# A decoder layer on eight cores: other places for weight loads, packed state products, and a limit on the loads under way

## The chip, the cores and the metric

One Trainium2 chip, eight cores. Every core runs the same program on its own 64 tokens and reads all weights. The metric is the device time of the slowest core, in microseconds (us); the kernel before takes 825.33 us (median of 3 runs, 825.3 to 825.8).

## The reference, cut to what matters

A layer of width 2048 on 512 tokens, in float32: sparse attention and a state-space branch side by side, gated and merged, then cross-attention into 256 memory tokens, then a gated MLP with a short convolution, then a norm.

```python
u = rms_norm(x, norm_mix)
q, k, v, qi, ki, wi, s_in, g_a, g_b = split(u @ w_in)
y_a = sparse_attention(q, k, v, qi, ki, wi, rel_bias)          # top 128 keys of each query
y_b = s5_branch(s_in, ...)                                     # 32 groups, 64 complex states each
z = sigmoid(g_a) * (y_a @ w_branch_a) + sigmoid(g_b) * (y_b @ w_branch_b)
x = x + z @ w_out
x = x + cross_attention(rms_norm(x), rms_norm(mem), w_cross_q, w_cross_kv, w_cross_o)
x = x + conv_ffn(rms_norm(x), w_up, conv_w, conv_b, w_down)
return rms_norm(x, norm_final)
# in s5_branch: the drive B u of every state, an associative scan over time, then C x
```

## The kernel before, in words

**The stream.** All weights lie in one tensor, cut into 257 units in the order of their use (STREAM, lines 112 to 125): s, keys and q, values and ga, gb, m (the memory's keys and values, sixteen units spread between the others), wa, glu, wb, wo, cq, co, up, down. A unit is at most 2048 columns on 128 partitions, 1 MB; an m unit is half of that. SP issues one DMA a unit, in the order ORDER (m units 2.5 units ahead of their use), and each has a place. There are seven places in the ring, and eleven more that open when what lay there is no longer used: two halves of x_area and one of late, three in s5_area (PAST_SLOT, TABLE_SLOT, TURN_SLOT), two late ones (FIRST_LATE), two more in s5_area (FIRST_S5, after gelu_done), one after the memory's work (MEM_SLOT). The units values and m stay in the ring, as their split into a high and a low part is written beside them.

**The plan.** OPENS and open_slots (lines 148 to 160) give the unit from which each place may be used; each unit in ORDER then gets the open place whose last unit is the oldest. BEFORE[u] is the unit that lay there. SP waits until PE has used it (the semaphore units_done; the load itself is line 916), or, for a place's first use, on the semaphore of what frees it (lines 935 to 957): for TURN_SLOT that the states of quarter 1 are ready, for FIRST_S5 on gelu_done, for FIRST_LATE on heads_turned.

```python
for _u in ORDER:
    _slot = min(open_slots(_u), key=lambda s: _last.get(s, -1))
```

SP waits in order: a load whose place is not free holds all behind it. Nothing else limits how many loads are under way.

**PE** goes through the stream unit by unit; feature_unit does one unit of q, ga, gb, wa, wb, memory_unit one m unit, and run and piece those of wo, cq, co, up and down. Between units stand jobs by hand: q_jobs, ga_jobs, gb_jobs, and the loop over wa. Their small products go to two side banks in turn (fill, ended, filled, read, copied); from memory_unit(0) on there is one side bank, as the other holds memory values.

**The state-space branch** is done in four quarters q. s5_turn and s5_past prepare the state from past windows (with POOL); s5_drive(q) multiplies the inputs by B: eight matmuls of 32 rows by 128 columns into two banks, all with rows 32q to 32q + 32. The last one is done in two halves (s5_drive_half) after wa units 0 and 1. ACT copies the banks to bu; DVE does unturn(q), scan(q), turn_back(q), which raises states_ready; PE's s5_out(q) multiplies by C: eight matmuls of 128 rows, 32 output partitions (32q on) and 66 columns; DVE's keep_y(q) adds the result. After keep_y(3) come gelu(0) and gelu(1), which raises gelu_done. A quarter q is the tiles j * 4 + q.

**The memory.** mem_squares(i), mem_low(i) (together memory(i)) and split_memory(k) on DVE, with their other half on ACT, prepare the memory's quarter i and the weight unit m of number k; memory_unit(k) waits for them.

Of the kernel before, what the change touches and what calls it, by code (L numbers as in the profile page):

```python
# [31 lines left out]
P = 128  # L32
D = 2048
T = 512
KD = D // P
# [91 lines left out]
for _u, (_name, _n) in enumerate(STREAM):  # L127
# [25 lines left out]
def open_slots(u):  # L153

    ring = list(range(RING))
    if STREAM[u][0] in ("values", "m"):
        return ring
    more = [s for s in range(RING, len(OPENS)) if u >= OPENS[s] and (s < MEM_SLOT or u < AT["up"] + KD)]
    return more + ring
# [19 lines left out]
def layer(nc, wstream, xt, memt, params, xrows, gfinal, b_re, b_im, c_re, c_im, rel, onehot, strips, out):  # L179
    ctx = ExitStack()  # L180
    with ctx:  # L181
# [183 lines left out]

        def high(u, n=SPLIT):

            return ring_parts[:, SLOT[u], SPLIT:SPLIT + n]

        def low(u, n=SPLIT):  # L370

            return ring_parts[:, SLOT[u], 0:n]
# [4 lines left out]
        def _(pe):  # L377
# [114 lines left out]
            def s5_past(q):  # L492
                def job():
                    pe.wait_ge(sem("s_kept"), QT)
                    for n in range(2):
                        copied(pe, f"powers{q}{n}")
                        b = fill(f"past{q}{n}")
                        for j in range(SB):
                            at = j * P + q * 2 * GC
# [5 lines left out]
            def s5_drive(q):  # L505
                def job():
                    copied(pe, "s_in")
                    r = slice(2 * GC * q, 2 * GC * (q + 1))
                    for n in range(2):
                        copied(pe, ("b_re", "b_im")[n])  # L510
                        b = fill(f"drive{q}{n}")
                        for j in range(SB):
                            ins = mm(b[:, j * P:(j + 1) * P], bbt[r, n, j, :], s_in[r, j, :], True, True)
                        ended(ins, f"drive{q}{n}")
                return job

            def s5_drive_half(q, n):

                r = slice(2 * GC * q, 2 * GC * (q + 1))
                b = fill(f"drive{q}{n}")  # L520
                for j in range(SB):
                    ins = mm(b[:, j * P:(j + 1) * P], bbt[r, n, j, :], s_in[r, j, :], True, True)
                ended(ins, f"drive{q}{n}")

            def s5_out(q):
                def job():
                    pe.wait_ge(sem("states_ready"), q + 1)
                    b = fill(f"y{q}")
                    r = slice(2 * GC * q, 2 * GC * (q + 1))
                    for j in range(SB):  # L530
# [160 lines left out]
            q_jobs = {0: [turn_s], 1: [turn_b], 4: [s5_turn(0)], 5: [s5_past(0)], 6: [s5_drive(0)], 7: [s5_turn(1)], 10: [s5_past(1)],  # L691
# [8 lines left out]
            def ga_ready(j):  # L700
                if j == 0:
                    pe.wait_ge(sem("keys_kept"), 1 + KVH)
                else:
# [3 lines left out]
                       6: [s5_drive(1)], 7: [s5_turn(3)], 12: [s5_past(3)]}  # L707
# [10 lines left out]
            def gb_ready(j):  # L718
                if j == 0:
                    pe.wait_ge(sem("q_kept2"), QUERY_MOVES[2])  # L720
                else:
# [4 lines left out]
                       9: [logits(4)], 10: [turn_prob(3), weigh(2)], 11: [s5_out(1), s5_drive(2)], 12: [logits(5)],  # L726
                       13: [turn_prob(4), weigh(3)], 14: [turn_prob(5)], 15: [weigh(4)]}
# [28 lines left out]
            s5_out(2)()  # L756
# [155 lines left out]
        def _(sp):  # L912
# [16 lines left out]
            for u in LOADS:  # L929
# [40 lines left out]
        def _(dve):  # L970
# [189 lines left out]
            def turns(q):  # L1160
# [4 lines left out]
                def coarse(r):  # L1165
                    return hi[:, 2 * r + 1, q::SB, :].unsqueeze(3).to_broadcast(shape)

                def fine(r):
                    return lo[:, 2 * r + 1, q::SB, :].unsqueeze(2).to_broadcast(shape)
# [29 lines left out]
            def scan(q):  # L1199

                dve.wait_ge(sem("past_done"), q + 1)
                for j in range(SB):
                    mag = s5p[:, 18, SB * j + q:SB * j + q + 1].to_broadcast([P, P])
# [20 lines left out]
            def keep_y(q):  # L1224

                b = filled(dve, f"y{q}")
                r = slice(2 * GC * q, 2 * GC * (q + 1))
                dve.wait_ge(sem("skip_ready"), 1)
                read(plus(y[r, :, :], b[r, 0:SB * WIN].rearrange("p (j t) -> p j t", j=SB), y_in[r, :, :]), f"y{q}")
# [357 lines left out]
        def _(act):  # L1587
# [74 lines left out]
            def s5_drive(q):  # L1662
                for n in range(2):
# [4 lines left out]
                    read(copy(bu[:, n, :, :], b[:, :].rearrange("p (j t) -> p j t", j=SB)), f"drive{q}{n}")  # L1668
# [17 lines left out]
            q_turns = {1: (turn_b, 0), 4: (s5_tables, 0), 5: (s5_past, 0), 6: (s5_drive, 0), 7: (s5_tables, 1), 10: (s5_past, 1),  # L1686
# [24 lines left out]
            def score_dots(n):  # L1711
                b = filled(act, f"dots{n // G}{n % G}")
                if n >= 2:
# [5 lines left out]
                        6: [(s5_drive, 1)], 7: [(s5_tables, 3)], 12: [(s5_past, 3)]}  # L1719
# [89 lines left out]
            split_memory(2)  # L1809
            s5_drive(3)  # L1810
            split_memory(3)
# [88 lines left out]
        def _(pool):  # L1900
# [52 lines left out]
            def powers_of(q):  # L1953
# [3 lines left out]
                def coarse(r):  # L1957
                    return hi[:, 2 * r, q::SB, ::-1].unsqueeze(3).to_broadcast(shape)

                def fine(r):  # L1960
                    return lo[:, 2 * r, q::SB, ::-1].unsqueeze(2).to_broadcast(shape)
# [17 lines left out]
            def past_ends(q):  # L1979
# [5 lines left out]
                def of(a):  # L1985
                    return a[:, :].rearrange("p (j c) -> p j c", c=2 * GC)[:, q::SB, :].unsqueeze(2).to_broadcast(shape)
# [18 lines left out]
            def past(q):  # L2005
# [6 lines left out]
                ar, ai = s5p[:, 19, q::SB], s5p[:, 21, q::SB]  # L2012
                step(nc.gpsimd.tensor_copy(sr, ends[:, 0, :, 0]))
                step(nc.gpsimd.tensor_copy(si, ends[:, 1, :, 0]))
                for m in range(1, PRE + 1):
                    if m == PRE:

                        ar, ai = s5p[:, 14, q::SB], s5p[:, 15, q::SB]
# [26 lines left out]
            def turns(q):  # L2045
# [8 lines left out]
                def coarse(r):  # L2054
                    return hi[:, 2 * r + 1, q::SB, :].unsqueeze(3).to_broadcast(shape)

                def fine(r):
                    return lo[:, 2 * r + 1, q::SB, :].unsqueeze(2).to_broadcast(shape)
# [186 lines left out]
```

## Time and profile before

| | us |
|---|---|
| median of 3 runs (lowest, highest) | 825.33 (825.3, 825.8) |
| the profiled execution, its own time | 826.58 |
| span of its slowest core, 3 | 824.6 |
| spans of the other cores | 812.3 to 821.2 |
| PE busy, core 3 | 746.7 |
| HBM read, core 3 | 254.61 MB, 310 GB/s over the span |

The profile is of one execution on the slowest of its cores. In its second part the span is cut into 40 slices of 20.6 us. PEclk is the granted clock of the matrix engine, PE the busy share of matmuls and PEld that of weight loads. A float32 matmul has two records.

### The profile page before, as it was taken

To read this page: it belongs to the slowest core of one execution; us is meant where nothing else is said; L and a number is where in the kernel's file an instruction comes from. 1 tells how busy PE (TensorE), PEld (TensorE's weight loads), DVE (VectorE), ACT (ScalarE), POOL (GpSimd) and SP (SyncE) were. 2 spreads that over 40 slices of the span, in tenths; PEclk is the share of its full clock that TensorE was granted. 3 is DMA by queue.
4 is the path that set the end of the run, shared out by engine and by line. 5 is a ranking of instruction groups with operands and counts; after the bars stand their busy time and mean duration, and the time that the engine had idled before them with its cause. 6 is when DMAs were issued, how large, how long until landed. Compare 5 with 4: busy or idle time off the path is not lost.

```text
span 824.6 us, 19958 instructions; the slowest of 8 cores (812.3 to 824.6 us)
## 1 busy us (share of the span) xinstructions
PE 746.7 (91%) x9112; PEld 424.2 (51%) x9112; DVE 292.4 (35%) x491; ACT 141.9 (17%) x251; POOL 204.0 (25%) x300
## 2 busy tenths in 40 slices
PE   7999999999899999999979999999999986666664
PEld 6778888588678888844463333333333241111110
DVE  6973246797255776430323012121212032000001
ACT  7731212221032413220112010000000000000001
POOL 0788888953502000000000003030303032000000
PEclk9999999999788888889999999999999999999998
DMA  9959888879996898999998999999999999999995
GB/s 258 323 171 247 277 267 281 280 272 321 339 338 231 304 327 286 336 343 344 335 342 294 334 342 343 341 332 338 346 339 344 329 342 345 341 333 345 344 342 178
DMA packets 42260, 257.21 MB, mean 312 GB/s; under 512 B 4832, under 2 KB 4832, under 8 KB 14400
## 3 DMA queue, kind: packets, MB, share of 16 engines
q1 hardware_dynamic: 40176, 251.37, 90.0%
q10 hardware_dynamic: 2000, 4.57, 2.3%
q8 instruction: 71, 1.16, 0.5%
q14 instruction: 13, 0.11, 0.0%
HBM read 254.61 MB, written 1.18 MB: 310 GB/s over the span
## 4 chain that ended last, share of the span: by engine, by line
PE 43%; DMA 20%; DVE 1%; issue 1%; ACT 0%; DVEq 0%; ACTq 0%
PE bank L400 42%; DMA x_area<-wstream 4%; DMA late<-wstream 4%; DMA keys_area<-wstream 4%; DMA ring<-wstream 4%; DMA s_area<-wstream 4%; PE bank L451 0%; DVE s_area L980 0%; ACT L1593 0%; DVE ring_parts L1023 0%; DVE late L1583 0%; ACT queries L1840 0%; DVE s_rows L986 0%; DVE s_area L983 0%; DVEq L181 0%
## 5 line engine op out<-in xcount | busy, mean ns | idle before, releaser
L1910 POOL TENSOR_TENSOR relu<-queries,par 128x1024 f32<-128x1024 f32 (+1 forms) x6 | 16.3, 2714 | 385.2 <-DVE queries L990 385.2
L1910 POOL TENSOR_TENSOR s_area<-s_area 128x512 f32<-128x512 f32 (+9 forms) x102 | 90.6, 888 | 31.2 <-ACT s_area L1596 23.5
L400 PE MATMUL bank<-ring,acc 128*32 128x512 f32 (+1 forms) x912 | 96.3, 559 | 1.6 <-DMA ring<-wstream 1.5
L400 PEld LDWEIGHTS bank<-window,ring 128*64 128x64 f32 x2368 | 77.0, 146 | 17.4 <-issue 16.5
L400 PE MATMUL bank<-window,ring 128*64 128x66 f32 x2368 | 81.6, 232 | 3.5 <-issue 3.5
L400 PE MATMUL bank<-x_area_parts,ring_parts 128*128 128x256 f32 (+1 forms) x352 | 83.2, 350 | 1.5 <-DVE ring_parts L1023 1.5
L400 PE MATMUL bank<-ring_parts,x_area_parts 128*128 128x512 f32 x224 | 67.3, 407 | 3.7 <-DVE ring_parts L1016 2.1
L400 PE MATMUL bank<-s_area,acc 128*32 128x512 f32 (+1 forms) x624 | 68.3, 576 | 0.4 <-DMA s_area<-wstream 0.4
L400 PEld LDWEIGHTS bank<-x_area_parts,ring_parts 128*128 128x128 f32 x352 | 56.0, 201 | 18.0 <-issue 8.1
L400 PEld LDWEIGHTS bank<-ring,acc 128*32 128x32 f32 x912 | 29.1, 110 | 63.7 <-issue 55.6
L1023 DVE TENSOR_TENSOR ring_parts<-ring,ring_parts 128x1024 fp32r<-128x1024 f32 (+2 forms) x39 | 43.3, 1118 | 51.4 <-ACT ring_parts L1596 51.1
L1548 DVE TENSOR_SCALAR late<-bank,small 128x512 f32<-128x512 f32 (+1 forms) x6 | 4.2, 706 | 147.3 <-PE bank L400 147.3
L986 DVE TENSOR_TENSOR s_rows<-s_rows,bank 128x512 f32<-128x512 f32 x8 | 5.5, 688 | 136.6 <-PE bank L400 136.6
L400 PE MATMUL bank<-ring,x_area 128*32 128x512 f32 x288 | 34.6, 598 | 17.7 <-DMA ring<-wstream 17.7
L400 PEld LDWEIGHTS bank<-ring_parts,x_area_parts 128*128 128x128 f32 x224 | 42.4, 198 | 13.0 <-DVE ring_parts L1016 2.3
L1596 ACT ACTIVATE ring_parts<-ring 128x1024 fp32r<-128x1024 f32 (+2 forms) x41 | 36.0, 894 | 63.2 <-DMA ring<-wstream 63.2
L400 PEld LDWEIGHTS bank<-s_area,acc 128*32 128x32 f32 x624 | 20.0, 110 | 44.3 <-issue 41.6
L400 PE MATMUL bank<-s_area,x_area 128*32 128x512 f32 x224 | 28.5, 629 | 15.1 <-DMA s_area<-wstream 15.1
L400 PE MATMUL bank<-x_area,acc 128*32 128x512 f32 (+1 forms) x336 | 33.6, 532 | 1.7 <-DMA x_area<-wstream 1.7
L1596 ACT ACTIVATE late<-bank,small 128x512 f32<-128x512 f32 (+1 forms) x12 | 7.8, 652 | 152.7 <-PE bank L400 152.7
L400 PE MATMUL bank<-late_parts,ring_parts 128*128 128x512 f32 x80 | 31.6, 395 | 0.0
L400 PE MATMUL bank<-late,acc 128*32 128x512 f32 (+1 forms) x288 | 30.8, 557 | 0.6 <-DMA late<-wstream 0.5
(276 smaller groups left out, 933.6 us busy)
## 6 DMA issues: line engine op xcount, KB each, us to landing
ring<-wstream SPq DMA_DIRECT2D x98, 1024.0 KB, 16.4
s_area<-wstream SPq DMA_DIRECT2D x55, 1024.0 KB, 21.7
x_area<-wstream SPq DMA_DIRECT2D x28, 1024.0 KB, 16.9
late<-wstream SPq DMA_DIRECT2D x25, 1024.0 KB, 18.4
ring<-wstream SPq DMA_DIRECT2D x23, 512.0 KB, 10.9
keys_area<-wstream SPq DMA_DIRECT2D x11, 1024.0 KB, 24.1
late<-xt SPq DMA_DIRECT2D x16, 256.0 KB, 15.9
ring<-wstream SPq DMA_DIRECT2D x8, 336.0 KB, 12.5
```

Of the source, the lines that this page charges most:

```text
L400: return nc.tensor.matmul(out_, lhs, rhs, start=start, stop=stop)
L986: return nc.vector.tensor_tensor(out_, a, b, ALU.add)
L1023: nc.vector.tensor_tensor(low(u, n), slots[SLOT[u]][:, 0:n], high(u, n).bitcast(F32), ALU.subtract).then_inc(sem("w_lo"), 1)
L1548: nc.vector.tensor_scalar(rows[:, 1, 0:w], banks[1][:, 0:w], small[:, 93:94], None, ALU.mult).then_inc(sem("up_rows1"), 1)
L1596: return nc.scalar.activation(out_, in_, ACT.Copy, scale=scale)
L1910: return nc.gpsimd.tensor_tensor(out_, a, b, op)
```

## The change

Five things. (1) FREE tells, in units of the stream, when each place is expected to come free; each unit takes the place that comes free first, and the fixed unit numbers of OPENS go. (2) Units m may lie in the ring or in the three places of x_area and late too; high and low take their address from place_parts. (3) A quarter q is now the tiles 4q to 4q + 3, so each tile j of a drive has its own 32 rows and each tile of an output its own 32 output partitions. s5_drive is cut into two jobs, tiles 0 and 2, then 1 and 3, one unit apart; the last drive into four. (4) The order of jobs changes around gb and wa, on DVE and on ACT. (5) SP waits, before a load, for the landing of an earlier one, so that at most 5 * 1024 columns (two and a half units of 1 MB) are under way. All else in the diff (other places of it are left out here) follows from (3): slices [q::SB] and [j * SB + q] become [q * SB:(q + 1) * SB] and [q * SB + j] on DVE and POOL. The last two pieces below are DVE's order and ACT's.

```diff
-OPENS = ([0] * RING + [UNITS["values"][1] + RING + 1] * 2 + [UNITS["values"][3] + RING + 3]
-         + [AT["gb"] + PAST_SLOT + i for i in (0, 4, 8)] + [AT["wa"] + FIRST_LATE - 3] * LATE_SLOTS
-         + [AT["glu"] + FIRST_S5 - 5] * S5_SLOTS + [END["m"] + MEM_SLOT])
...
+FREE = {X_SLOT: UNITS["values"][1], TAIL_SLOT: UNITS["values"][1], X2_SLOT: UNITS["values"][3], PAST_SLOT: AT["gb"],
+        TABLE_SLOT: AT["gb"] + 3, TURN_SLOT: AT["gb"] + 9, MEM_SLOT: END["m"]}
+FREE |= {FIRST_LATE + i: UNITS["m"][1] for i in range(LATE_SLOTS)} | {FIRST_S5 + i: AT["glu"] - 3 for i in range(S5_SLOTS)}
+def places_for(u):
+    if STREAM[u][0] == "m":
+        return range(PAST_SLOT)
+    if u < AT["values"] or STREAM[u][0] == "values":
+        return range(RING)
+    return range(MEM_SLOT + 1 if u < AT["up"] + KD else MEM_SLOT)
...
-    _slot = min(open_slots(_u), key=lambda s: _last.get(s, -1))
+    _slot = min(places_for(_u), key=lambda s: (_last.get(s, FREE.get(s, -1)), s not in _last, s))
...
+UNDER_WAY = 5 * SPLIT
+LANDED = {}
+_first, _sum = 0, 0
+for _i, _u in enumerate(LOADS):
+    _sum += SIZES[_u]
+    while _sum > UNDER_WAY:
+        _sum -= SIZES[LOADS[_first]]
+        LANDED[_u] = LOADS[_first]
+        _first += 1
...
             def s5_drive(q, h):
                 def job():
+                    if h == 0:
...
+                        for i in range(2):
+                            open_banks[q, i] = fill(f"drive{q}{i}")
+                    else:
+                        pe.wait_ge(sem("drive_half"), DRIVES[q])
                     for n in range(2):
-                            ins = mm(b[:, j * P:(j + 1) * P], bbt[r, n, j, :], s_in[r, j, :], True, True)
+                        for i in range(2):
+                            j = 2 * i + h
+                            r = slice(2 * GC * j, 2 * GC * (j + 1))
+                            at = (2 * h + n) * P
+                            ins = mm(open_banks[q, i][:, at:at + P], bbt[r, n, q, :], s_in[r, q, :], True, True)
...
             def s5_out(q):
...
-                    r = slice(2 * GC * q, 2 * GC * (q + 1))
-                    for j in range(SB):
-                        for n in range(2):
-                            ins = mm(b[r, j * WIN:(j + 1) * WIN], cc[:, n, j * SB + q, :], xs[:, n, j, :], n == 0, n == 1)
+                    for n in range(2):
+                        for j in range(SB):
+                            r = slice(2 * GC * j, 2 * GC * (j + 1))
+                            ins = mm(b[r, 0:WIN], cc[:, n, q * SB + j, :], xs[:, n, j, :], n == 0, n == 1)
...
-            s5_out(2)()
             for k in range(HEADS):
                 feature_unit("wa", k, lambda i: ya[:, i, :], wa_bank, wa_ready)
+                if k == 0:
+                    s5_out(2)()
+                if k < 4:
+                    last_drive(k // 2, k % 2)
                 if k % 2 == 1:
                     memory_unit(M_FIRST + k // 2)
-                if k in (0, 1):
-                    s5_drive_half(3, k)
...
+                if u in LANDED:
+                    sp.wait_ge(sem(f"raw{SLOT[LANDED[u]]}"), 16 * (USE[LANDED[u]] - (SLOT[LANDED[u]] == SLOT[0])))
                 load(u)
...
             turn_back(2)
+            mem_squares(1)
             keep_y(2)
-            memory(1)
+            mem_low(1)
             split_memory(2)
+            split_memory(3)
             unturn(3)
-            split_memory(3)
+            split_memory(4)
             scan(3)
             turn_back(3)
-            split_memory(4)
...
             split_memory(2)
+            split_memory(3)
             s5_drive(3)
-            split_memory(3)
```

The jobs: in q_jobs s5_drive(0, 0) at 6, s5_drive(0, 1) at 7, s5_turn(1) moves from 7 to 8; in ga_jobs the same at 6, 7 and 8 with drive 1 and s5_turn(3); in gb_jobs drive 2 at 11 and 12, logits(5) moves from 12 to 13, turn_prob(4) and weigh(3) from 13 to 14, turn_prob(5) from 14 to 15. ACT's turns move with them.

## Rows read from the trace of the kernel before

**Rows 1.** The page: PE in 40 slices, and what the DMA moved

```profile
PE   7999999999899999999979999999999986666664
...
GB/s 258 323 171 247 277 267 281 280 272 321 339 338 231 304 327 286 336 343 344 335 342 294 334 342 343 341 332 338 346 339 344 329 342 345 341 333 345 344 342 178
```

**Rows 2.** The chain that ended last, in order: start, duration, what

```profile
451.97 193.52 PE bank L400 x1799
...
814.88 1.97 PE bank L400 x16
```

**Rows 3.** Core 3 by stage: busy time, then clock, DMA share, GB/s

```profile
260.00:360.00 100.00, 97.53 (x1452) 81.56 (x1451) 58.58 (x102) 30.38 (x47) 0.00 (x0) 0.81 0.92 315
...
440.00:460.00 20.00, 20.00 (x190) 6.57 (x183) 4.30 (x9) 3.79 (x8) 0.00 (x0) 1.00 0.85 290
```

**Rows 4.** SP and DMA around 446 us: the issue, then the stretches

```profile
445.57 0.33 SPq L916 DMA_DIRECT2D ring<-wstream  x1
...
446.80:448.00 1.20, 1.20 (x12) 0.13 (x4) 0.00 (x0) 0.00 (x0) 0.00 (x0) 1.00 0.00 0
```

**Rows 5.** Three cores: span and mean granted clock

```profile
core 0: 812.3 us, clock 0.994
...
core 3: 824.6 us, clock 0.953
...
core 7: 820.7 us, clock 0.982
```

**Rows 6.** PE's groups by shape: busy us, mean ns

```profile
L400 PE MATMUL bank<-ring,acc 128*32 128x512 f32 x768 | 87.9, 592 | 0.8 <-DMA ring<-wstream 0.8
...
L400 PE MATMUL bank<-s_in,s_area 32*128 32x128 f32 x64 | 9.2, 295 | 0.0
...
L400 PE MATMUL bank<-acc,s_area 128*64 128x66 f32 x192 | 7.2, 243 | 0.0
...
L400 PE MATMUL bank<-kit,queries 64*32 64x512 f32 x96 | 6.5, 601 | 1.6 <-ACT relu L1715 1.6
...
L400 PE MATMUL bank<-s_area 128*32 128x66 f32 x64 | 4.9, 237 | 1.7 <-DVE s_area L1220 1.7
```

**Rows 7.** Timeline around the wa units: start, duration, what, idle before

```profile
284.77 1.27 PE L400 MATMUL bank<-s_area 128*32 128x66 f32 x16 [0.97 <-DVE s_area L1220]
...
286.60 1.96 DVE L1271 TENSOR_REDUCE score<-relu 128x256 f32<-128x1024 f32 x1
...
295.34 1.14 PEld L400 LDWEIGHTS bank<-s_in,s_area 32*128 32x128 f32 x8 [0.40 <-issue]
...
302.73 1.89 PE L400 MATMUL bank<-x_area_parts,ring_parts 128*128 128x256 f32 x12 [1.50 <-DVE ring_parts L1023]
```

**Rows 8.** ACT's copy of drive 0 and DVE's unturn(0)

```profile
95.20 0.60 ACT L1596 ACTIVATE s_area<-bank 128x512 f32<-128x512 f32 x1 [0.30 <-PE bank L400]
...
116.77 6.04 DVE L980 TENSOR_TENSOR s_area<-s_area 128x512 f32<-128x512 f32 x4
```

**Rows 9.** Core 3's short stretches, then one of core 7

```profile
249.30:254.10 4.80, 4.80 (x108) 3.79 (x104) 4.10 (x10) 0.98 (x3) 1.79 (x9) 0.81 0.03 7
256.00:259.00 3.00, 3.00 (x74) 2.88 (x74) 1.37 (x5) 0.00 (x0) 2.02 (x9) 0.81 1.01 423
318.90:321.00 2.10, 2.10 (x39) 2.02 (x34) 2.06 (x2) 2.10 (x5) 0.00 (x0) 0.81 0.02 4
...
318.00:320.00 2.00, 2.00 (x42) 1.93 (x37) 2.00 (x2) 2.00 (x6) 0.00 (x0) 1.00 0.07 23
```

**Rows 10.** Issues at 318.7 and 445.6 us: us to landing

```profile
s_area<-wstream SPq DMA_DIRECT2D x1, 1024.0 KB, 6.5
...
ring<-wstream SPq DMA_DIRECT2D x1, 1024.0 KB, 6.7
```

**Rows 11.** PE's two longest waits put down to issue

```profile
213.49 3.13 PE L400 MATMUL bank<-window,ring 128*64 128x66 f32 x52 [3.50 <-issue]
...
426.20 0.74 PE L400 MATMUL bank<-late 128*32 128x128 f32 x19 [2.22 <-issue]
```

More of the change, by code:

```diff
@@ L364, in set_used @@
                 used(eng, name)
+        place_parts = ([ring_parts[:, i, :] for i in range(RING)]
+                       + [x_area_parts[:, 0:WIDE], late_parts[:, 0:WIDE], x_area_parts[:, WIDE:2 * WIDE]])
         def high(u, n=SPLIT):
-            return ring_parts[:, SLOT[u], SPLIT:SPLIT + n]
+            return place_parts[SLOT[u]][:, SPLIT:SPLIT + n]
         def low(u, n=SPLIT):
-            return ring_parts[:, SLOT[u], 0:n]
+            return place_parts[SLOT[u]][:, 0:n]
         block = ctx.enter_context(nc.Block())
@@ L503, in s5_past, with s5_drive @@
                 return job
-            def s5_drive(q):
+            open_banks = {}
+            DRIVES = {0: 1, 1: 2, 2: 3}
+            def s5_drive(q, h):
                 def job():
-                    copied(pe, "s_in")
-                    r = slice(2 * GC * q, 2 * GC * (q + 1))
-                    for n in range(2):
-                        copied(pe, ("b_re", "b_im")[n])
-                        b = fill(f"drive{q}{n}")
-                        for j in range(SB):
-                            ins = mm(b[:, j * P:(j + 1) * P], bbt[r, n, j, :], s_in[r, j, :], True, True)
-                        ended(ins, f"drive{q}{n}")
-                return job
@@ L517, in s5_drive_half @@
[L517 to L523, printed above, removed]
+                    if h == 0:
+                        copied(pe, "s_in")
+                        copied(pe, "b_re")
+                        copied(pe, "b_im")
+                        for i in range(2):
+                            open_banks[q, i] = fill(f"drive{q}{i}")
+                    else:
+                        pe.wait_ge(sem("drive_half"), DRIVES[q])
@@ new lines, in job @@
+                    for n in range(2):
+                        for i in range(2):
[3 more added lines that the diff above has]
+                            ins = mm(open_banks[q, i][:, at:at + P], bbt[r, n, q, :], s_in[r, q, :], True, True)
+                            if h == 1 and n == 1:
+                                ended(ins, f"drive{q}{i}")
+                    if h == 0:
+                        ins.then_inc(sem("drive_half"), 1)
@@ new lines, in s5_drive, with last_drive @@
+                return job
+            def last_drive(i, h):
+                if h == 0:
+                    open_banks[3, i] = fill(f"drive3{i}")
+                else:
+                    pe.wait_ge(sem("drive_half"), 4 + i)
+                j = 2 * i + h
+                r = slice(2 * GC * j, 2 * GC * (j + 1))
+                for n in range(2):
+                    at = (2 * h + n) * P
+                    ins = mm(open_banks[3, i][:, at:at + P], bbt[r, n, 3, :], s_in[r, 3, :], True, True)
+                if h == 1:
+                    ended(ins, f"drive3{i}")
+                else:
+                    ins.then_inc(sem("drive_half"), 1)
@@ L528, in job @@
                     b = fill(f"y{q}")
-                    r = slice(2 * GC * q, 2 * GC * (q + 1))
-                    for j in range(SB):
-                        for n in range(2):
-                            ins = mm(b[r, j * WIN:(j + 1) * WIN], cc[:, n, j * SB + q, :], xs[:, n, j, :], n == 0, n == 1)
+                    for n in range(2):
+                        for j in range(SB):
+                            r = slice(2 * GC * j, 2 * GC * (j + 1))
+                            ins = mm(b[r, 0:WIN], cc[:, n, q * SB + j, :], xs[:, n, j, :], n == 0, n == 1)
                     ended(ins, f"y{q}")
@@ L1226, in keep_y @@
                 b = filled(dve, f"y{q}")
-                r = slice(2 * GC * q, 2 * GC * (q + 1))
                 dve.wait_ge(sem("skip_ready"), 1)
-                read(plus(y[r, :, :], b[r, 0:SB * WIN].rearrange("p (j t) -> p j t", j=SB), y_in[r, :, :]), f"y{q}")
+                read(plus(y[:, q, :], b[:, 0:WIN], y_in[:, q, :]), f"y{q}")
             for u in range(2, 4):
@@ L1667, in s5_drive @@
                         act.wait_ge(sem("states_ready"), q)
-                    read(copy(bu[:, n, :, :], b[:, :].rearrange("p (j t) -> p j t", j=SB)), f"drive{q}{n}")
+                    read(copy(bu[:, :, 2 * n:2 * n + 2, :], b[:, :].rearrange("p (h n t) -> p n h t", h=2, n=2)), f"drive{q}{n}")
             copied(act, "bias_near")
@@ L1985, in of @@
                 def of(a):
-                    return a[:, :].rearrange("p (j c) -> p j c", c=2 * GC)[:, q::SB, :].unsqueeze(2).to_broadcast(shape)
+                    return a[:, :].rearrange("p (j c) -> p j c", c=2 * GC)[:, q * SB:(q + 1) * SB, :].unsqueeze(2).to_broadcast(shape)
                 vr, vi = vsum[:, 0, :, :, :], vsum[:, 1, :, :, :]
```

38 lines of the change are left out of this document (16 added, 22 removed).

## The prediction, made before the run

> **What bounds it now.** I read the page's slices first [rows 1]: PE is 90% busy or more nearly everywhere, but in the last seven slices only about 60%, while the DMA moves 330 to 345 GB/s. So there are two bounds, one after the other. The chain that ended last says where they change hands [rows 2]: 193.5 us of matmuls up to 645 us, then only landings of loads, behind which PE does its last 16 matmuls at 814.88 us.
>
> The end is thus the time at which the weight queue last ran dry, and from there what was left to load at the DMA's rate. Core 3 by stage [rows 3] shows 315 GB/s from 260 to 360 us and a last dip, to 290 GB/s, between 440 and 460. SP's own row shows the cause [rows 4]: the load issued at 445.57 us had waited for a place that matmuls of the cross-attention output free, and from 446.8 to 448.0 the DMA moved nothing. Counting the plan (lines 148 to 174), this is stream unit 139; it takes the place of unit 121, and it and those behind it are 118 loads. From 448.0 to 814.88 are 366.9 us, 3.11 us a load.
>
> Core 3's granted clock was 0.81 of full between 260 and 360 us [rows 3] and 0.953 on the whole; core 0, at 0.994, ended 12 us earlier, core 7 4 us [rows 5]. So on the slowest core two things are worth time: what lets PE finish unit 121 earlier, one for one, and what changes the 3.11 us. Holes in the DMA ahead of 440 us are worth nothing there as long as PE reaches that gate last. The profiled execution took 826.6 us, its span of 824.6 and 2.0 around it; the median of the other runs is 825.3, and differences worked out in the profile are taken off that. About 0.2% (1.7 us) is what a measurement of this kernel can tell from no change.
>
> **The change, part by part.**
> State outputs (s5_out). Each call is eight matmuls, 16 records, all in one column group: 64 records, 4.9 us, 77 ns a record [rows 6]. The change spreads the four tiles over four column groups. With two groups the same shape takes 7.2/192 = 37.5 ns a record [rows 6], half; with four it lies between 19 and 37.5. Of 1.23 us a call I take 0.75 off, nearer to the quarter, four times: 3.0 us (2.4 to 3.7).
>
> State drives. 64 records, 9.2 us busy [rows 6], one row group at a time. The change runs two row groups at once into two banks. That row groups overlap is shown by the indexer's products, in two row groups and four column groups: 6.5/96 = 68 ns a record of 512 columns, against 87.9/768 = 114 ns in four column groups [rows 6]. I take half of 9.2 away, 4.6 us. Against it stand five more groups of this shape between others (three drives are cut in two, the last from two into four); before one such group PE's weight loads sat idle 0.40 us [rows 7]. That is 2.0 us; net 2.6 us (-2.0, if nothing overlaps, to 4.6).
> The Trainium skill, "TensorEngine Tiling (Array Packing)", section Tiling Modes, states that a change of tiling mode drains the engine. By that rule an added group pays on its way in and out, ten times the 0.40 us, the drives give 0.6 us, and the time would be 820.3. The row shows such a pause going in; none stands in the rows for the way out.
>
> The order around 284 to 315 us [rows 7]. PE waits 0.97 us for the states of quarter 2, as s5_out(2) stands ahead of the first wa unit; behind it the wait is covered. PE waits 1.50 us at 302.7 for the low half of a memory unit, which on DVE stands behind unturn(3), and that behind ACT's copy of the last drive; with split_memory(3) ahead, this goes too. Late next: once memory_unit(0) has run there is one side bank, so last_drive(0, 0), now right behind s5_out(2), waits for keep_y(2), which stands on DVE behind mem_squares(1), 1.96 us from 286.6 in its largest part. I put 0.5 us on this, and 0.6 us on memory unit 2, whose low half stands behind the same chain. Net 2.5 - 1.1 = 1.4 us (0 to 2.5). The last drive ends two units later; unturn, scan and turn back then end about where s5_out(3) stands, so I leave that at 0 within these bounds.
>
> Drives 0 to 2 moved by one unit: ACT's second copy of drive 0 starts at 95.2 us, DVE's unturn(0) at 116.8 [rows 8], so 21 us cover it. The later jobs of gb move together, and no PE wait stands there. Nothing.
>
> Places in the order in which they come free. Before, SP stood in front of places that open late (the states, gelu_done): the DMA moved nearly nothing from 249.3 to 254.1 us and from 318.9 to 321.0, and on core 7 from 318 to 320 [rows 9]. The new plan puts places already used there. Memory units leave the ring for three more places; their split costs the same there. On core 3 all this is worth nothing, because of its gate; on core 7 it closes 2 us or more, which keeps that core behind core 3's new end.
>
> The limit on loads under way. SP now also waits, before each 1 MB load, until the load two before has landed; only loads, and at two places a quarter of the memory, stand behind that wait. At each issue one load is still under way, 3.1 us of work. A load issued at 318.7 us to an empty queue has no data moving 2.3 us later [rows 9] and lands after 6.5 [rows 10]: need and cover are nearly equal. From below: nothing is lost, or a little won, as one core can go faster than 340 GB/s; from 256 to 259 us it moved 423 [rows 9], so a short bubble is caught up. From above: two loads in 6.5 us are 3.25 us each, 0.14 us more, 118 times: 16.5 us. I take 0, from the 423 GB/s row, since a bubble reaches only engines that are ahead of the slowest.
> The Trainium skill, "HBM Reference", section on top, states some 358 GB/s for each of two streaming cores and some 425 for one alone: by it the memory is the limit and the wait costs nothing; rows at 340 and at 423 agree with both levels. By "DMA: Bandwidth & Descriptors", section Anatomy of one DMA, 2 us and the bytes at 436 GB/s make 4.4 us a load, 2.2 with two under way, again without loss; the measured 6.5 is longer, and it decides.
>
> The sum: 3.0 + 2.6 + 1.4 = 7.0 us earlier at unit 121 and nothing behind it: 825.3 - 7.0 = 818.3 us. The terms' bounds add up to 0.4 and 10.8 us, 814.5 to 824.9.
>
> **The rivals.**
> A, starved DMA, slower. With two loads under way latency sets the rate from the gate to the end: 3.25 us a load, 818.3 + 16.5 = 834.8 us. For it: landings of 6.5 and 6.7 us on an empty queue [rows 10]. Against: there no other load covered the start. It decides from 3.17 us a load on (7.0/118 = 0.06 more), where the gain is gone.
> B, the gain ends early. PE's gain is real, but cores whose DMA was full at that gate don't follow, and the slowest of them, like core 7 only 4 us behind core 3 [rows 5], sets the time: 825.3 - 4 = 821.3. Against: their holes at 319 us are gates that open.
> C, more than forecast. PE's waits put down to issue, 3.5 us at 213.5 and 2.2 us at 426.2 [rows 11], come in stretches with a full DMA; if a short weight queue takes these 5.7 us away, 812.6. Against: no row ties them to the queue's length.
> D, no change: the packing overlaps nothing, the outputs give 2.4 us and the added groups eat 2.0: 825.
>
> **How the numbers follow.** Forecast 0.44; A and its weaker forms (above 827) 0.18; B 0.18; C 0.11; D (823.7 to 827) 0.09. Faster by over 0.2%: 0.44 + 0.18 + 0.11 = 0.73; within 0.2% 0.09; slower 0.18. The range takes in the forecast's bounds, B, C to its edge, D, and A up to a loss of 10 us: 812 to 829. The likeliest case's own range is 814.5 to 824.9.
>
> **What would show it.** Right: output groups of 16 records near 0.5 us, not 1.27; drive records at half the busy time; no wait on a low half at 303 us; the issue of unit 139 near 438.6 us; no empty DMA at 249 and 319; 3.11 us a load to the end, each landing 6 to 8 us after its issue. Wrong: over 3.15 us a load in the last stretch (A); a slowest core whose queue was never dry, ending above 820 (B); the gate ahead of 436 us, with shorter waits on issue (C); drives not cut (D).

## The result, and the profile after

The changed kernel takes 863.41 us (861.07 to 865.96), the kernel before 825.55 us on the same chip: ratio 1.0456, 95% interval 1.0429 to 1.0484. It is slower by 38 us. The forecast was 818.3 us, with a range of 812 to 829: wrong in its direction.

The page of the changed kernel, its slowest core being core 0; compare the slices of PE and GB/s with [rows 1]:

```profile
span 864.2 us, 20191 instructions; the slowest of 8 cores (848.6 to 864.2 us)
...
PE   8999999898989979998899998888877776655665
...
DMA  8959877889999999989888989998888998889984
GB/s 265 332 140 284 300 239 259 299 284 317 307 336 336 338 321 318 313 281 297 306 316 300 326 301 309 320 311 312 306 323 283 306 307 292 294 313 322 325 301 172
...
PE 49%; DMA 41%; DVE 5%; issue 2%; ACT 2%; SPq 0%; DVEq 0%; ACTq 0%
```

From the 18th slice on the core moves some 280 to 325 GB/s, where core 3 moved 330 to 345 before but for its one slice of 294, and PE thins out some slices earlier. Loads (DMA) now make up 41% of the chain that ended last. Section 6 of the page has the time from issue to landing, of the changed kernel:

```profile
ring<-wstream SPq DMA_DIRECT2D x105, 1024.0 KB, 6.9
s_area<-wstream SPq DMA_DIRECT2D x55, 1024.0 KB, 6.8
```

That is near the 6.5 and 6.7 us of [rows 10]. But now two loads share each such time. SP's issues on core 0 (start, duration) show what lies between two of them, about one load's work each:

```profile
640.73 0.33 SPq L951 DMA_DIRECT2D ring<-wstream  x1
643.44 0.33 SPq L951 DMA_DIRECT2D s_area<-wstream  x1
647.18 0.33 SPq L951 DMA_DIRECT2D ring<-wstream  x1
650.20 0.33 SPq L951 DMA_DIRECT2D late<-wstream  x1
```

Four stretches of core 0, first in the changed kernel and then in the same kernel without the new wait (the experiment below). The last three columns are clock, DMA share (the mean busy share of the core's 16 DMA engines) and GB/s:

```profile
440.00:460.00 20.00, 20.00 (x190) 6.12 (x186) 1.15 (x7) 0.20 (x1) 0.00 (x0) 1.00 0.89 313
500.00:520.00 20.00, 20.00 (x192) 6.01 (x184) 2.23 (x4) 1.37 (x2) 0.00 (x0) 1.00 0.88 300
640.00:660.00 20.00, 15.62 (x144) 4.08 (x140) 0.00 (x0) 0.00 (x0) 0.00 (x0) 1.00 0.81 281
740.00:760.00 20.00, 12.40 (x94) 2.43 (x87) 0.00 (x0) 0.00 (x0) 0.00 (x0) 0.91 0.81 290
```

```profile
440.00:460.00 20.00, 20.00 (x186) 6.41 (x190) 1.84 (x8) 0.20 (x1) 0.00 (x0) 1.00 1.00 337
500.00:520.00 20.00, 20.00 (x192) 6.03 (x188) 0.00 (x0) 0.66 (x1) 0.00 (x0) 1.00 1.00 338
640.00:660.00 20.00, 17.35 (x240) 7.35 (x236) 6.81 (x6) 1.38 (x2) 8.00 (x3) 1.00 1.00 338
740.00:760.00 20.00, 14.60 (x112) 3.17 (x112) 0.00 (x0) 0.00 (x0) 0.00 (x0) 0.91 1.00 343
```

The DMA engines stand idle for 11 to 19% of the time, in stretches in which they have no pause without the wait. These are not long gaps such as those of [rows 9], but short ones all along. From 600 to 700 us the share of core 3 in 40 slices of 2.5 us each is, with the wait and then without it:

```profile
DMA  7989979899999799998686998999989998999898
```

```profile
DMA  9999999999999999999999999999999999999999
```

All 16 engines of core 0 together stood idle for only 0.1 us between 500 and 800 us, so it is single engines that run dry. The packets themselves are no slower: one of 8 KB takes 309 ns on the median with the wait as without it.

The books of the slowest cores (core 0 after, core 3 before): unit 139 landed at 454.4 us instead of 452.3, 2.1 us later; the 117 loads behind it came every 3.410 us instead of 3.099, +36.4; the end stood 10.8 us behind the last landing instead of 9.8, +1.0. Together 39.5 us, of the 39.6 between the spans of 864.2 and 824.6 [rows 5]. In these books "us a load" is always the time between the landings of unit 139 and of the last unit, over 117.

What the other parts of the change did can be read on TensorE. The two groups of core 3, to be laid beside [rows 6]:

```profile
L412 PE MATMUL bank<-s_in,s_area 32*128 32x128 f32 x64 | 7.8, 313 | 1.3 <-DVE y L1024 1.3
...
L412 PE MATMUL bank<-s_area 128*32 128x66 f32 x64 | 1.9, 241 | 0.9 <-DVE s_area L1258 0.8
```

The outputs fell from 4.9 to 1.9 us, the drives from 9.2 to 7.8, and the first of the last drives has a new wait for the addition of y. One more new wait is 6 us long on core 0 (2.8 us on core 1, 1.7 on core 5, none on the others); ACT has it first, then PE:

```profile
308.58 1.06 ACT L1783 ACTIVATE relu<-x_area 128x1024 f32<-128x1024 f32 x1 [6.56 <-DMA x_area<-memt]
...
314.94 1.36 PEld L412 LDWEIGHTS bank<-x_area_parts,ring_parts 128*128 128x128 f32 x6 [6.32 <-DVE ring_parts L1061]
```

A quarter of the memory is issued by SP behind the waits for landed loads, so it comes late. SP's places had long been free by then. At unit 139 on this core (its place free at 430.8 us, earlier than the 432.9 before on this core) the load went out at 448.61, 17.8 us late:

```profile
444.46 0.33 SPq L951 DMA_DIRECT2D ring<-wstream  x1
448.61 0.33 SPq L951 DMA_DIRECT2D x_area<-wstream  x1
```

The other cores' loads went out 0.4 to 14.4 us behind their free place. So the gate moved forward, on core 3 from 445.6 to 438.2 us, where 438.6 was forecast, and by 2.6 us in the mean of the eight cores; but it had stopped being the gate.

### The profile page after: what moved, and what is told of

Same layout as the page of the kernel before. It is cut to its first block, busy times and chain, and to the rows that moved or that the text cites. A ratio compares the mean times of both kernels' runs of the same rounds, so it can differ in the third digit from the quotient of the medians.

```text
span 864.2 us, 20191 instructions; the slowest of 8 cores (848.6 to 864.2 us)
## 1 busy us (share of the span) xinstructions
PE 739.1 (86%) x9112; PEld 403.3 (47%) x9112; DVE 290.0 (34%) x491; ACT 141.0 (16%) x251; POOL 203.7 (24%) x300
## 4 chain that ended last, share of the span: by engine, by line
PE 49%; DMA 41%; DVE 5%; issue 2%; ACT 2%; SPq 0%; DVEq 0%; ACTq 0%
PE bank L412 48%; DMA ring<-wstream 16%; DMA s_area<-wstream 11%; DMA x_area<-wstream 6%; DMA late<-wstream 4%; DMA keys_area<-wstream 2%; DVE s_area L1018 1%; PE bank L463 1%; DMA x_area<-memt 1%; DVE s_area L1243 1%; DMA late<-xt 1%; DVE acc L1327 1%; DVE ring_parts L1061 0%; ACT x_area_parts L1634 0%; DVE late_parts L1122 0%
## 5 line engine op out<-in xcount | busy, mean ns | idle before, releaser
L412 PE MATMUL bank<-ring,acc 128*32 128x512 f32 (+1 forms) x936 | 101.5, 570 | 16.8 <-DMA ring<-wstream 16.8
L412 PEld LDWEIGHTS bank<-window,ring 128*64 128x64 f32 x2368 | 72.4, 138 | 18.5 <-issue 17.6
L412 PE MATMUL bank<-x_area_parts,ring_parts 128*128 128x512 f32 (+1 forms) x280 | 71.9, 359 | 6.2 <-DVE ring_parts L1061 6.2
L412 PE MATMUL bank<-ring,x_area 128*32 128x512 f32 x288 | 39.0, 667 | 23.5 <-DMA ring<-wstream 23.5
L412 PE MATMUL bank<-ring_parts,x_area_parts 128*128 128x512 f32 x188 | 56.5, 400 | 2.7 <-DVE ring_parts L1054 1.6
L412 PEld LDWEIGHTS bank<-x_area_parts,ring_parts 128*128 128x128 f32 x280 | 45.8, 194 | 18.8 <-DVE ring_parts L1061 8.0
L1061 DVE TENSOR_TENSOR ring_parts<-ring,ring_parts 128x1024 fp32r<-128x1024 f32 (+2 forms) x33 | 36.1, 1100 | 42.7 <-ACT ring_parts L1634 42.4
L412 PEld LDWEIGHTS bank<-ring_parts,x_area_parts 128*128 128x128 f32 x188 | 35.0, 193 | 10.8 <-DVE ring_parts L1061 1.9
L1634 ACT ACTIVATE ring_parts<-ring 128x1024 fp32r<-128x1024 f32 (+2 forms) x35 | 29.9, 865 | 45.9 <-DMA ring<-wstream 45.8
L412 PEld LDWEIGHTS bank<-ring,x_area 128*32 128x32 f32 x288 | 8.3, 117 | 53.4 <-DMA ring<-wstream 40.0
```

Source lines behind the costliest of these rows:

```text
L412: return nc.tensor.matmul(out_, lhs, rhs, start=start, stop=stop)
L1061: nc.vector.tensor_tensor(low(u, n), slots[SLOT[u]][:, 0:n], high(u, n).bitcast(F32), ALU.subtract).then_inc(sem("w_lo"), 1)
L1634: return nc.scalar.activation(out_, in_, ACT.Copy, scale=scale)
```

## The experiments

The theory after this reading (D, depth): the limit alone makes the loss, since two loads that need 6.8 us from issue to landing come at one per 3.4 us. The rival (P): the new places, the order and the products cost time of their own.

**Without the limit, and the limit alone.** The first kernel is the changed one with this taken out, and the lines that make `LANDED`:

```diff
-                if u in LANDED:
-                    sp.wait_ge(sem(f"raw{SLOT[LANDED[u]]}"), 16 * (USE[LANDED[u]] - (SLOT[LANDED[u]] == SLOT[0])))
                 load(u)
```

> The changed kernel with the wait for landed loads taken out and all else kept. Theory D (depth): with only two loads of 1 MB under way and 6.8 us from issue to landing a core gets one load per 3.4 us; without the wait it gets one per 3.05 to 3.1 us, and what the state products and the new order save on TensorE comes through: 815 to 822 us, and the landings lie 15 to 35 us behind the issues again. Rival P (places and order): the new places, the new order and the products cost time of their own: 830 us or more. If part is P's, the time lies between 822 and 830.

Measured: ratio 0.9952 (0.9924 to 0.998), and 3.09 to 3.12 us a load on all cores. The time itself, 824.2 us, lies above the 815 to 822 expected of D; the kernel before took 827.5 on that chip, so the ratio is what can be compared. The second is the kernel before with `LANDED` and this wait added and nothing else.

> The kernel before with nothing but the wait for landed loads (at most two and a half units under way). Theory D: the limit alone makes the loss, 858 to 872 us (ratio 1.04 to 1.056), with 3.4 us a load behind the point from which the weights bound. Rival P: under 840 us, since the loss would be in places and order.

Measured: 868.44 us, ratio 1.051 (1.0472 to 1.0548), with 3.36 to 3.44 us a load. The limit makes all of the loss; P falls. It costs 1.0456/0.9952 = 5% in the one kernel and 5% in the other.

**How many loads are enough.** One line changes, the number of loads of 1 MB that may be under way with the new one being 1, 3 and 4 instead of 2. The diff is that of limit15; in limit35 the factor is 7, in limit45 it is 9:

```diff
-UNDER_WAY = 5 * SPLIT
+UNDER_WAY = 3 * SPLIT
```

> The changed kernel with at most three and a half units under way. Theory D: three loads in about 9.3 us are 3.1 us each, so the limit no longer costs: 816 to 826 us. Rival S (every wait costs): it is the wait on the landing by itself, a release of SP and a fresh issue behind it, that leaves a hole at each load whatever the depth: 835 us or more.

> The changed kernel with at most four and a half units under way. Theory D: as without a limit, within 3 us of it: 814 to 822 us, landings some 13 us behind the issues. Rival S: 835 us or more. A third view, that a short queue helps the cores that share a memory, would make it faster than without any limit by over 2 us.

> The changed kernel with at most one and a half units under way, so one full load at a time. Theory D (depth) says that a load period is the time from issue to landing shared by the loads under way: 6.8 us for two, 9.2 for three. By it one alone takes 4.3 to 5.0 us, which is then the period, for all loads from about unit 57 on and for the tail of 118: 1,020 to 1,150 us. Rival F (a fixed hole of 0.3 us at each load, whatever the depth) gives 3.7 us a load and under 920 us.

Section 6 of the page, of limit15, limit35 and limit45, in this order:

```profile
ring<-wstream SPq DMA_DIRECT2D x105, 1024.0 KB, 5.0
```

```profile
ring<-wstream SPq DMA_DIRECT2D x105, 1024.0 KB, 9.1
```

```profile
ring<-wstream SPq DMA_DIRECT2D x105, 1024.0 KB, 12.0
```

| loads under way | issue to landing, us | that over the number | us a load, eight cores | ratio to before |
|---|---|---|---|---|
| 1 | 5.0 | 5.0 | 5.13 to 5.21 | 1.485 (1.4788 to 1.4912) |
| 2 | 6.8 | 3.4 | 3.35 to 3.41 | 1.0456 (1.0429 to 1.0484) |
| 3 | 9.1 | 3.0 | 3.10 to 3.12 | 0.9942 (0.991 to 0.9975) |
| 4 | 12.0 | 3.0 | 3.09 to 3.12 | 0.9955 (0.9924 to 0.9985) |
| no limit | 33 at the end | | 3.09 to 3.12 | 0.9952 (0.9924 to 0.998) |

With one, two and three the third column gives the fourth to within 0.2 us. From three on the core gets no more than one load in 3.1 us, however many wait. Rival S, a hole at every wait whatever the depth, falls with the third line: the wait is there and costs nothing. So does F, a fixed hole, with the first: 5.1 to 5.2 us a load, not 3.7. The third view, that a short queue helps, falls too. For one load the expectation, 1,020 to 1,150 us, was too low (1,233.55): a load alone took 5.0 us, with 0.2 more between loads, not 4.3 to 5.0 in all.

Windows of core 3 with one load under way show the same from the DMA's side:

```profile
740.00:760.00 20.00, 13.12 (x88) 2.70 (x80) 0.00 (x0) 0.00 (x0) 0.00 (x0) 0.83 0.56 206
```

**Where along the way it costs.** The wait is kept only for some units. The diff is that of limit_tail; limit_head has `u < 139`, limit_to_wa `u < AT["wa"]`:

```diff
-                if u in LANDED:
+                if u in LANDED and u >= 139:
```

> The changed kernel with the wait for landed loads only from unit 139 on. If the loss of the tail is 118 loads x 0.3 us and nothing else, it ends 33 to 37 us behind the run without a wait: 853 to 860 us. If the loss is mostly made before unit 139 (unit 139 issued up to 18 us late), it ends under 840.

> The changed kernel with the wait for landed loads only before unit 139. Behind it 3.10 us a load again. Unit 139 landed at 446 to 454 us with the wait and at 439 to 450 without: 822 to 832 us, so 3 to 8 us behind the run without a wait. If the head carried the loss: over 840.

> The changed kernel with the wait for landed loads only before the first unit of wa (unit 74). In the run of the kernel before with the limit alone, TensorE reached unit 69 4.6 us earlier than without it, with short fetches of its instructions as a possible reason. If that holds and the few late loads are made up by unit 139, this is the fastest so far: 813 to 819 us. If the gain needs the limit up to unit 121 or the loads are not made up: 820 to 828 us.

Measured: the tail alone 1.0375 (1.0327 to 1.0424), the head alone 1.0041 (1.0021 to 1.0062), up to wa 1.0046 (1.0009 to 1.0082). Against the 0.9952 without a limit, the tail costs 4.2% (35 us), which is 117 x 0.3, and the head 0.9% (7 us). The kernel without a limit was measured on another chip than these three; by the intervals the parts are good to some 3 to 5 us. The last run missed both of its expectations. On it unit 139 was issued the moment its place came free, at 429 to 440 us, but landed 10 to 16 us later (5 to 13 in the run without a limit), behind a queue that had not caught up.

**Number or bytes.** Each load is issued as two transfers, the limit of two and a half units staying. In `halves` these are 64 partitions each, in `cols_limit` and `cols_free` (which has no limit) half of the columns of all 128 partitions. The diff is that of the last two; left out is that every wait for a landing now counts 32 in place of 16:

```diff
-                src = bass.AP(tensor=wstream.tensor, offset=OFFSETS[u], ap=[[n, P], [1, n]])
-                sp.dma_start(slots[SLOT[u]][:, 0:n], src).then_inc(sem(f"raw{SLOT[u]}"), 16)
+                for i in range(2):
+                    src = bass.AP(tensor=wstream.tensor, offset=OFFSETS[u] + i * n // 2, ap=[[n, P], [1, n // 2]])
+                    sp.dma_start(slots[SLOT[u]][:, i * n // 2:(i + 1) * n // 2], src).then_inc(sem(f"raw{SLOT[u]}"), 16)
```

> The changed kernel with each load issued as two transfers of 64 partitions, one right behind the other, and the same limit of two and a half units: as many bytes under way, twice as many transfers. If what counts is the bytes under way, and the hole between a landing and the first bytes of the next issue, nothing changes: 3.35 to 3.45 us a load, ratio 1.035 to 1.055. If it is the number of transfers under way, four of them give the 3.10 us of the run with three or four loads: ratio under 1.01.

> The changed kernel without the wait for landed loads, each load as two transfers over all 128 partitions, 512 KB each (4 KB a partition). It gives the price of the split itself: if packets of 4 KB go as fast per byte, 0.993 to 1.00 and 3.10 to 3.15 us a load; if each packet has a fixed part that shows, 3.3 us a load or more and over 1.03.

> The same split with the limit of two and a half units kept: as many bytes under way as in the changed kernel, four transfers instead of two, each over all partitions. If bytes under way are what counts: 0.3 us a load more than the same split without the limit, as with whole loads, so some 35 to 45 us behind it. If the number of transfers counts: within 5 us of it.

The halves by partitions took 1163.65 us (ratio 1.4073, 1.4003 to 1.4143), outside both expectations, and can't tell: the DMA engines had no pause at all, and yet moved a third less. Core 3 of that run:

```profile
640.00:660.00 20.00, 11.13 (x96) 2.71 (x96) 0.00 (x0) 0.00 (x0) 0.00 (x0) 1.00 1.02 224
```

The halves by columns do tell. Without the limit they took 842.05 us (1.0163, 1.0123 to 1.0203, between the two values expected) and 3.2 us per MB; with it 906.41 us (1.094, 1.0896 to 1.0984) and 3.6. Four transfers of 512 KB under way are no better than two of 1 MB: the limit costs 64 us here, more than the 42 with whole loads and more than the 35 to 45 expected. So more transfers under way do not help while the bytes stay the same. SP still waits for whole loads of 1 MB here; a wait for each half was not run.

**Where the gain of 7.0 us went.** First the places: `old_places` is the changed kernel without the limit and with the old `open_slots`, `places_only` the kernel before with the new `places_for` and `place_parts`.

```diff
-    _slot = min(places_for(_u), key=lambda s: (_last.get(s, FREE.get(s, -1)), s not in _last, s))
+    _slot = min(open_slots(_u), key=lambda s: _last.get(s, -1))
```

> The changed kernel without the wait for landed loads and with the places chosen as before; the packed products and the new order stay. If the places are worth nothing, as the forecast had it for the slowest core: within 1.5 us of the run with the new places, ratio 0.993 to 0.998 to the kernel before. If they give 2 us or more: ratio 0.999 or above.

> The kernel before with nothing but the new choice of places. Ratio 0.998 to 1.001 if the places are worth nothing; 0.995 to 0.998 if they are worth the 2 us that the empty stretches of one core had shown.

Measured: 0.9957 (0.9932 to 0.9983) and 1.0011 (0.9986 to 1.0036). The places are worth nothing that can be measured.

Then the order, three edits of the kernel without the limit, the second of which takes back a part of the new order: the last drives one unit later; the third output ahead of wa with `keep_y(2)` ahead of the squares and each memory unit ahead of its drive; and `keep_y(2)` alone. The first hunk is that of `later_drives`, the second all of `y_first` and a part of `old_order`:

```diff
-                if k < 4:
-                    last_drive(k // 2, k % 2)
+                if 1 <= k < 5:
+                    last_drive((k - 1) // 2, (k - 1) % 2)
...
-            mem_squares(1)
             keep_y(2)
-            mem_low(1)
+            memory(1)
```

> The changed kernel without the wait for landed loads, with the last drives one unit later (behind wa units 1 to 4). TensorE waited 1.3 to 2.3 us for the addition of y before the first of them. If that wait is time lost: it goes, unit 121 is done 1 to 2 us earlier and the ratio is 0.991 to 0.994. If what follows (the state scan, the last output) then comes late instead: 0.995 or above, with a longer wait at the output.

> The changed kernel without the wait for landed loads, with the third output back ahead of wa, the addition of y back ahead of the memory squares on VectorE, and the memory unit ahead of the drive after each wa unit. The wait for y before the first of the last drives goes. If the new order is what gives back the gain of the products: ratio 0.990 to 0.994. If the new order is worth its 1.4 us: 0.996 to 0.998. If it makes no difference: 0.994 to 0.996.

> The changed kernel without the wait for landed loads, with the addition of y for the third output ahead of the memory squares on VectorE, all else kept. TensorE's wait of 0.8 to 2.1 us before the first of the last drives should go. If nothing comes in its place, unit 121 is done 1 to 2 us earlier than in the run without this edit on the same chip. If the memory unit's low half, now later on VectorE, becomes the wait (it did where the order was put back further), it is 0 to 2 us slower.

> The changed kernel without the wait for landed loads once more, on the same chip as the run beside it. The first time its ratio to the kernel before was 0.9952 with an interval of 0.9924 to 0.998. If the saving of about 3 us on TensorE before unit 121 comes through one for one: 0.994 to 0.998 again. If the first ratio was a matter of the chip: 0.998 to 1.002.

Measured: later drives 0.9994 (0.997 to 1.0017), old order 0.998 (0.9962 to 0.9999), both on the chip of `old_places` (0.9957). On another chip, y first 0.9913 (0.9893 to 0.9932), and beside it the kernel without the limit 0.9933 (0.9914 to 0.9953), a little below the 0.994 to 0.998 expected. PE's waits between 266 and 330 us on core 0, in total, times and longest; first without the limit (nolimit_again), then with y first, then the old order, the later drives and, last, `old_places`:

```profile
PE bank L403 <- DVE y L1012: 2.1, 1, 2.1
PE bank L403 <- DVE s_area L1246: 1.5, 1, 1.5
```

```profile
PE bank L403 <- DVE ring_parts L1049: 1.8, 1, 1.8
PE bank L403 <- DVE s_area L1246: 1.5, 1, 1.5
PE bank L403 <- DVE y L1012: 0.4, 1, 0.4
```

```profile
PE bank L403 <- DVE s_area L1245: 4.0, 2, 2.3
PE bank L403 <- DVE ring_parts L1048: 3.1, 2, 2.1
```

```profile
PE bank L403 <- DVE ring_parts L1049: 6.0, 2, 4.0
PE bank L403 <- DVE s_area L1246: 0.9, 1, 0.9
```

```profile
PE bank L403 <- DVE y L1012: 2.1, 1, 2.1
PE bank L403 <- DVE s_area L1246: 1.1, 1, 1.1
```

With y first the waits trade places: the one for y shrinks from 2.1 to 0.4 us and one of 1.8 us for the low half of a memory unit comes. The sum is the same (3.6 and 3.7 us), unit 121 is done at 434 us in the mean of the eight cores with and without the edit, not the 1 to 2 us earlier that was hoped for, and the two ratios don't differ by more than their intervals. The kernel with y first was the fastest that was run, 819.5 us against 826.59.

The old order and the later drives are to be laid beside `old_places`, the same kernel but for places that are worth nothing, as all profiles of that chip have a granted clock of 0.88 to 0.89. Its waits for DVE add up to 3.2 us on core 0, those of the old order to 7.1, those of the later drives to 6.9. From unit 16 to unit 121 it took 357.8 us in the mean of the eight cores, the old order 360.9, the later drives 361.1, and `places_only`, which has the old products and the whole old order, 361.8. These are single executions whose cores lie some 10 us apart. By them and by the ratios (0.998 against 0.9957) the part of the order that was taken back is worth 2 to 3 us; 0.998 is the upper edge of what was expected if the order is worth its 1.4 us.

## Why the prediction was wrong, step by step

**The limit on loads under way: the step that failed.** The prediction took 0 "from the 423 GB/s row". That row shows how fast a core can go in a short stretch in which two loads, issued within 0.4 us into an empty queue, are both in full flow. It does not show what a core gets when each new load starts only as an earlier one has landed: there it lost 0.3 us a load and caught nothing up. It stated too that one load under way is "3.1 us of work", against a start of more than 2.3 us, and called need and cover nearly equal. That compares the mean work with the latency. But the wait releases only when the slowest of 16 DMA engines has finished its share, and by then the others have part of the next load behind them (the landings of one load's shares lay 1.4 to 1.7 us apart on the median). In every load the engines ahead run dry. That single engines run dry is in the trace; that the wait for the slowest share is why is argued. What is shown by experiment is the depth table.

**The bound from above was too low as well.** It had the right form, two loads in the time from issue to landing, with 6.5 us from an empty queue: 3.25 us. With a neighbour under way the time is 6.8 and the load comes every 3.35 to 3.41, so 0.3 us more and not 0.14. The tail lost 36.4 us, where the bound gave 16.5. And it was applied only to the loads behind the gate: the head, in which SP fell behind its free places (17.8 us by unit 139 on core 0) and took the memory quarter with it, costs another 0.9%, where the prediction said that holes ahead of 440 us are worth nothing "as long as PE reaches that gate last". That condition was stated and not tested against the new wait.

The Trainium skill, "DMA: Bandwidth & Descriptors", section Anatomy of one DMA, has a fit of 2 us and the bytes at 436 GB/s, made on DMAs that GpSimd issues. The 4.4 us that the prediction works out from it for one load is thus an estimate, and for a path that these loads, issued by SP, don't take; it was then halved for two under way. One at a time the runs show 5.0 us, near it; but the second of two lands after 6.8, not 4.4, so the halving was the larger error.

The Trainium skill, "HBM Reference", section on top, gives each of two streaming cores some 358 GB/s; by it the wait was to cost nothing. The 337 to 343 GB/s without the limit come within 6% of that, the 281 to 313 with it don't: here a core came near the figure only with three or more loads under way.

**Rival A** was the right mechanism with the wrong price: 834.8 us against 863.41. Its argument against itself, that in the 6.5 us "no other load covered the start", counted a cover that there isn't.

**State outputs:** 3.0 us off forecast, 3.0 measured. **Drives:** forecast were 4.6 us off the busy time, less 2.0 for the pauses of five added groups, net 2.6. The busy time fell by 1.4 us (9.2 to 7.8), and the idle time of PE's weight loads ahead of this group, without the wait for y, rose from 0.7 to 1.3 us on core 3: both terms were too large. Net that is 0.8. **Order:** 1.4 forecast. On core 0 the waits of PE at this place add up to 4.0 us before (2.0 for the states, 2.0 for low halves) and 3.6 without the limit, so 0.4; the wait for y, put at 0.5, was 2.1. But a part of the order taken back cost 2 to 3 us, so these rows understate what the order is worth. **Places and moved drives:** nothing forecast and nothing measured for the places; of the moved drives one waits 0.5 us for y in gb. The rows thus add up to 3.7 us in place of 7.0; how it is shared between products and order stays open.

From unit 16 to unit 121 the cores with a mean granted clock above 0.97 took 350.2 us before and 347.1 and 347.2 in the two runs without the limit, 3 us less; the ratios of the two runs, 0.9952 and 0.9933, are 4.0 us (1.7 to 6.3) and 5.5 us (3.9 to 7.1). The size of this part was off, not its sign.

**Rival C** is there too, hidden under the loss. PE's waits put down to issue between 200 and 430 us are, as a mean of eight cores, 13.2 us before, 9.6 in the changed kernel, 10.1 with the limit alone and 13.1 without it. Core 0 before and after:

```profile
PE bank L400 <- issue: 16.0, 14, 3.6
```

```profile
PE bank L412 <- issue: 10.0, 6, 2.6
```

These means mix in cores with a mean clock of 0.94 to 0.96, which have only 6 to 9 us of such waits, limit or no limit. On the cores above 0.97 alone they are 15.3 us before, 11.6 in the changed kernel, 10.1 with the limit alone and 14.7 without it. A short weight queue thus takes some 4 to 5 us of these waits away, where 5.7 was the rival's figure, and with the limit alone unit 121 was done 345.6 us behind unit 16, 4.6 us earlier than before. The prediction had ruled it unlikely, for want of a row. It is worth about a tenth of what the same limit costs. Long ones like those of [rows 11] did not go: the longest of core 0 went from 3.6 to 2.6 us.

**D**, no change, did not come about: without the limit both ratios lie below 1. **B**, a gain that ends early, is not ruled out. In the second run without the limit no core's 16 DMA engines stood idle together for more than 0.2 us at any time behind 187 us, and the time of that execution, 821.0 us, is above 820: both are B's sign, and 821.3 was its price. In the first such run the slowest core (824.4 us, clock 0.959) did stand dry, for 2.1 us at 443 us. What ends the gain short of the forecast's 7.0 stays open.

## What to carry to other kernels

A limit on transfers under way must be set by the time from issue to landing as it is with the neighbours under way, divided by the number allowed, and this has to be below the time that one transfer takes without a limit: here 6.8/2 = 3.4 against 3.1 lost 5%, 9.1/3 = 3.0 lost nothing. Look at this quotient for every load of the stretch that sets the end, since 0.3 us counts a hundredfold there; and take the rate of a short stretch in full flow as no evidence for what the starts between loads cost. A limit of three or four loads under way cost nothing here.

## What the hardware showed

Splitting a load into two transfers of 64 partitions each made the DMA engines slower, not idler: 224 GB/s at a share of 1.02, against 338 at 1.00 for transfers over 128 partitions without the limit. Packets of 8 KB took some 590 ns on the median there and 309 ns in the runs with whole loads. Splitting by columns, 4 KB a partition, took 3.2 us per MB instead of 3.1.

One load of 1 MB alone lands after 5.0 us and gives the core 206 GB/s in the stretch shown; two under way give 281 to 313 on core 0; with three a load takes 3.10 to 3.12 us, as with no limit.
